# A mixture-of-experts layer on one core: which weight pieces stay in fp32, how far ahead halves are made, and how many blocks a loop turn holds

**Profile.** One profiled execution on the slowest core, in us unless ns is written; L12 is line 12 of the kernel. 1 busy time (PEld: TensorE's weight loads), 2 busy tenths in 40 slices (PEclk: granted clock), 3 DMA queues, 4 the chain that ended last, 5 costly groups with the idle time before them and its releaser, 6 DMA issues.

```text
span 1656.2 us, 19814 instructions
## 1 busy us (share of the span) xinstructions
PE 1562.3 (94%) x6815; PEld 1112.9 (67%) x6815; DVE 1196.1 (72%) x918; ACT 954.0 (58%) x772; POOL 338.3 (20%) x253
## 2 busy tenths in 40 slices
PE   7999999995999999999999999999999999999981
PEld 6997777894776766767667666666757667654441
DVE  3215645648887888878888788887788887767757
ACT  4234435334666676666767666676666666655442
POOL 1000000101111332313233132341313423111110
PEclk9999999997999999999999999999999999999995
DMA  7222123354899999999999999998988989899864
GB/s 235 82 97 77 51 77 120 94 204 172 295 349 349 374 389 371 395 360 361 394 365 392 365 367 374 363 390 361 394 343 365 383 362 392 345 350 356 354 251 179
DMA packets 100715, 492.56 MB, mean 297 GB/s; under 512 B 13472, under 2 KB 37536, under 8 KB 48384
## 3 DMA queue, kind: packets, MB, share of 16 engines
q1 hardware_dynamic: 91792, 471.13, 73.0%
q0 software_dynamic: 8880, 20.86, 3.6%
HBM read 484.86 MB, written 17.56 MB: 303 GB/s over the span
## 4 chain that ended last, share of the span: by engine, by line
PE 78%; DVE 10%; issue 6%; ACT 4%; DMA 2%; DVEq 0%; SPq 0%; ACTq 0%; POOLq 0%
PE ps L1441 13%; PE ps L1442 13%; PE ps L1443 13%; PE ps L1663 9%; PE ps L1664 8%; PE ps L1723 8%; PE ps L1733 5%; PE ps L1633 3%; ACT whi L891 2%; PE ps L1670 2%; DVE gu L1300 2%; DVE wlo L1334 1%; DMA raw<-in_w_down 1%; PE ps L1516 1%; PE ps L1536 1%
## 5 line engine op out<-in xcount | busy, mean ns | idle before, releaser
L1334 DVE TENSOR_TENSOR wlo<-raw,whi 128x2048 fp32r<-128x2048 f32 x329 | 744.2, 2284 | 168.0 <-ACT whi L891 167.7
L891 ACT ACTIVATE whi<-raw 128x2048 fp32r<-128x2048 f32 x329 | 616.7, 1910 | 98.5 <-DMA raw<-in_w_gate_up 36.5
L1441 PE MATMUL ps<-whi,xth 128*128 128x512 f32 x512 | 207.2, 405 | 16.2 <-DVE xtl L1279 11.1
L1442 PE MATMUL ps<-wlo,xth 128*128 128x512 f32 x512 | 202.3, 395 | 0.0
L1443 PE MATMUL ps<-whi,xtl 128*128 128x512 f32 x512 | 202.1, 395 | 0.0
L1663 PE MATMUL ps<-whi,xth 128*128 128x512 f32 x432 | 177.0, 410 | 10.7 <-DVE wlo L1334 10.5
L1664 PE MATMUL ps<-wlo,xth 128*128 128x512 f32 x432 | 169.4, 392 | 0.0
L607 POOL COPY cur_y<-yidx 64x1 int32 (+3 forms) x34 | 47.3, 1391 | 446.8 <-DVE yb L1325 259.1
L1723 PE MATMUL ps<-raw,x_whole 128*64 128x512 f32 x288 | 131.3, 598 | 0.0
L1441 PEld LDWEIGHTS ps<-whi,xth 128*128 128x128 f32 x512 | 97.8, 191 | 47.5 <-issue 17.9
L975 DVE TENSOR_TENSOR wlo<-raw,whi 128x2048 fp32r<-128x2048 f32 x26 | 59.6, 2292 | 93.3 <-ACT whi L700 93.3
(11 more groups left out here) (325 smaller groups left out, 2438.3 us busy)
## 6 DMA issues: line engine op xcount, KB each, us to landing
raw<-in_w_gate_up SPq DMA_DIRECT2D x272, 1024.0 KB, 7.5
raw<-in_w_down SPq DMA_DIRECT2D x136, 1024.0 KB, 7.0
raw<-in_w_in SPq DMA_DIRECT2D x18, 1024.0 KB, 5.0
raw<-y_dram SPq DMA_DIRECT2D x8, 1024.0 KB, 9.1
raw<-in_w_mix_out SPq DMA_DIRECT2D x4, 1024.0 KB, 5.0
x_in<-in_x SPq DMA_DIRECT2D x4, 512.0 KB, 5.3
raw<-in_w_attn_out SPq DMA_DIRECT2D x2, 1024.0 KB, 5.0
raw<-in_w_sgu_out SPq DMA_DIRECT2D x2, 1024.0 KB, 5.1
```

Of the source, the lines that this page charges most:

```text
L891: nc.scalar.activation(whi_b[split_slot(step, j)][:], raw_b[j % RAW_B][:], ACT.Copy).then_inc(high_made, 1)
L1334: nc.vector.tensor_tensor(wlo_b[split_slot(step, j)][:], raw_b[j % RAW_B][:], whi_b[split_slot(step, j)][:].bitcast(F32), ALU.subtract).th ...
L1441: nc.tensor.matmul(out_ap, sta[0], mov[0], start=first, stop=False)
L1442: nc.tensor.matmul(out_ap, sta[0], mov[1], start=False, stop=False)
```

**Old kernel.**

- time, median of 3 (lowest to highest): 1657.79 us (1655.89 to 1658.33)
- the profiled execution's own time: 1657.97 us
- its span: 1656.2 us
- mean granted TensorE clock: 0.977
- TensorE busy: 1562.3 us (94%)
- VectorE busy: 1196.1 us (72%)
- ScalarE busy: 954.0 us (58%)
- GpSimd busy: 338.3 us (20%)
- chain of waits: TensorE, VectorE, ScalarE, DMA: 78%, 10%, 4%, 2%
- in the stretch 1040 to 1140 us: TensorE, VectorE, ScalarE busy: 99.37, 82.00, 65.21 of 100 us
- in the same stretch: DMA share, rate: 0.91, 365 GB/s

**Reference program.**

```python
def clamped_swiglu(gu):
    gate, up = gu[..., 0::2], gu[..., 1::2]
    gate = jnp.minimum(gate, SWIGLU_LIMIT)
    up = jnp.clip(up, -SWIGLU_LIMIT, SWIGLU_LIMIT)
    return gate * jax.nn.sigmoid(SWIGLU_ALPHA * gate) * (up + 1.0)

def moe_ffn(x, w_router, b_router, w_gate_up, b_gate_up, w_down, b_down):
    # logits, top 4 of 32 experts, softmax of the four weights,
    # tokens sorted by expert and padded to blocks of rows
    ...
    def expert_block(args):
        e, xb = args
        hid = clamped_swiglu(xb @ w_gate_up[e] + b_gate_up[e])
        return hid @ w_down[e] + b_down[e]
    ...
```

**Change tried.** Down pieces 10, until now fp32 in the steps of alternating widths, are split like the others; of such a pair of steps only gate/up pieces 2 and 5 of the narrow one stay fp32 (`WHOLE`). The table for two narrow blocks in a row is unchanged. A pair then has 22 split pieces instead of 20, which is no multiple of the 4 buffer pairs, so that a turn of the hardware loop holds two pairs (`GROUP`), and `turns` counts the fp32 pieces' tokens. Halves are made three pieces ahead of the piece in use instead of two (`LOOK`). The bias products contract over 128 rows instead of 64, the lower 64 rows being zeros that GpSimd writes once.

```diff
-IDENT, DIST, ROUTE_CONSTS, LATE_CONSTS = 2, 4, 18, 28
+IDENT, DIST, ZEROED, ROUTE_CONSTS, LATE_CONSTS = 2, 4, 5, 19, 29
 CONSTS = 16 * (3 + GROUPS + 1)
 PAIRS = 12
-WHOLE = {(True, False): (10,), (False, True): (2, 5, 10), (False, False): (4, 6, 9, 11)}
+GROUP, LOOK = 2, 3
+WHOLE = {(False, True): (2, 5), (False, False): (4, 6, 9, 11)}
...
-        selh = at(A0 + 56 * K, [2 * E, P], F32R, "selh")
+        selh = at(A0 + 56 * K, [P, P], F32R, "selh")
...
-        bias = at(B0 + 36 * K, [2 * E, 3 * D], F32R, "bias")
+        bias = at(B0 + 36 * K, [P, 3 * D], F32R, "bias")
...
-        def loop_pair(i):
-            return later(static_step(5), i * (static_step(7).done - static_step(5).done), i * 2 + 5), \
-                later(static_step(6), i * (static_step(8).done - static_step(6).done), i * 2 + 6)
+        def loop_steps(i):
+
+            more = static_step(5 + 2 * GROUP).done - static_step(5).done
+            return [later(static_step(5 + k), i * more, i * (2 * GROUP) + (5 + k)) for k in range(2 * GROUP)]
+
+        def turns(pick, s, i=None):
+
+            def up_to(last):
+                return sum(bool(pick(static_step(b))) for b in range(3, last + 1))
+
+            if i is None:
+                return up_to(s)
+            return i * (up_to(5 + 2 * GROUP) - up_to(5)) + up_to(s)
...
             pool.dma_start(wr[:], w_router[0].rearrange("(k p) e -> p k e", p=P)).then_inc(wr_loaded, 16)
+            step(nc.gpsimd.memset(bias[2 * E:P, :].bitcast(F32), 0.0))
...
-                nc.gpsimd.tensor_copy(dst[is_wide][:, 0:cols], selt[:, bass.ds(e, 1)].broadcast_to((2 * E, cols))).then_inc(signal, 1)
+                nc.gpsimd.tensor_copy(dst[is_wide][:, 0:cols], selt[:, bass.ds(e, 1)].broadcast_to((P, cols))).then_inc(signal, 1)
...
@@ scalar @@
             tokens_high(1, wide(1))
+            loop_high(static_step(1), 2)
             gated(0, wide(0))
...
                 for j in range(PER_E):
-                    ahead(step, j + 2)
+                    ahead(step, j + LOOK)
                     if j == 4:
...
             final = end_step(nb)
-            loop_high(final, 2)
             hidden_high(nb - 1, False)
...
@@ vector @@
                 for j in range(PER_E):
-                    ahead(step, j + 2)
+                    ahead(step, j + LOOK)
                     if j == 0:
                         hidden(s - 1, step.before)
...
-            with dve.Fori(0, PAIRS) as i:
-                a, b = loop_pair(i)
-                block_step(a, i + 1)
-                block_step(b, i + 2)
+            with dve.Fori(0, PAIRS // GROUP) as i:
+                for k, step in enumerate(loop_steps(i)):
+                    block_step(step, i * GROUP + (1 + (k + 1) // 2))
...
@@ tensor @@
             pe.wait_ge(bias_made, 2)
+            pe.wait_ge(pool_made, ZEROED)
...
-            with pe.Fori(0, PAIRS) as i:
-                narrow_step, wide_step = loop_pair(i)
-                block_step(narrow_step, i + 2, i * 2 + 3)
-                block_step(wide_step, None, i * 2 + 4)
+            with pe.Fori(0, PAIRS // GROUP) as i:
+                for k, step in enumerate(loop_steps(i)):
+                    block_step(step, turns(whole_x, 5 + k, i), turns(whole_h, 5 + k, i))
```

More of the change, by code:

```diff
@@ L202, in build @@
         biasr = at(A0 + 119 * K, [2 * E, 3 * D], F32, "biasr")
-        selh = at(A0 + 56 * K, [2 * E, P], F32R, "selh")
[L204 to L207, removed]
+        selh = at(A0 + 56 * K, [P, P], F32R, "selh")
+        seld = at(A0 + 56 * K + 512, [P, P], F32R, "seld")
+        nselh = at(A0 + 58 * K, [P, P], F32R, "nselh")
+        nseld = at(A0 + 58 * K + 512, [P, P], F32R, "nseld")
+        selt = at(A0 + 57 * K, [P, BLOCKS], F32, "selt")
         xgat = at(A0 + 60 * K, [P, D], F32, "xgat")
@@ L501, in _ @@
                 block_step(static_step(s))
-            with sp.Fori(0, PAIRS) as i:
-                for step in loop_pair(i):
+            with sp.Fori(0, PAIRS // GROUP) as i:
+                for step in loop_steps(i):
                     block_step(step)
@@ L680, in _ @@
                 block_step(static_step(s), wide(s + 2))
-            with pool.Fori(0, PAIRS) as i:
-                for step in loop_pair(i):
+            with pool.Fori(0, PAIRS // GROUP) as i:
+                for step in loop_steps(i):
                     block_step(step, step.now)
@@ L786, in _ @@
             act.wait_ge(bias_loaded, 16 * 4)
-            nc.scalar.activation(bias[:], biasr[:], ACT.Copy).then_inc(bias_made, 1)
+            nc.scalar.activation(bias[0:2 * E, :], biasr[:], ACT.Copy).then_inc(bias_made, 1)
             mix_high(N_IN + 7)
@@ L937, in _ @@
                 block_step(static_step(s))
-            with act.Fori(0, PAIRS) as i:
-                for step in loop_pair(i):
+            with act.Fori(0, PAIRS // GROUP) as i:
+                for step in loop_steps(i):
                     block_step(step)
@@ L1348, in _ @@
             tokens_low(1, wide(1))
+            loop_low(static_step(1), 2)
             def block_step(step, narrow):
@@ L1385, in _ @@
             y_sum(nb - 2, yb[0:HALF, :], nb - N_WIDE - 2)
-            loop_low(final, 2)
             hidden_low(nb - 1, False)
@@ L1763, in _ @@
             for s in (1, 2, 3, 4):
-                block_step(static_step(s), 1, s - 2)
-            with pe.Fori(0, PAIRS) as i:
-                narrow_step, wide_step = loop_pair(i)
-                block_step(narrow_step, i + 2, i * 2 + 3)
-                block_step(wide_step, None, i * 2 + 4)
+                block_step(static_step(s), turns(whole_x, s), turns(whole_h, s))
+            with pe.Fori(0, PAIRS // GROUP) as i:
+                for k, step in enumerate(loop_steps(i)):
+                    block_step(step, turns(whole_x, 5 + k, i), turns(whole_h, 5 + k, i))
             for s in (29, 30):
-                block_step(static_step(s), s - 15, s - 2)
+                block_step(static_step(s), turns(whole_x, s), turns(whole_h, s))
             pe.wait_ge(tables_ready, 1)
@@ L1773, in _ @@
             with pe.Fori(31, nb) as e:
-                block_step(end_step(e), e - 15, e - 2)
+                block_step(end_step(e), e + (turns(whole_x, 31) - 31), e + (turns(whole_h, 31) - 31))
             final = end_step(nb)
```

**Predicted.** The prediction took VectorE's work at each step's end, not TensorE's, to bound the alternating blocks. It summed 1657.8 + 13 (13 pairs) - 6 (last narrow steps) to about 1665 us, range 1637 to 1680.

**After the run.** Slower: a run takes 4.6% more time than it did.

| | before | after |
|---|---|---|
| time, median | 1656.95 us (1655.89 to 1658.33) | 1734.51 us (1731.26 to 1735.61) |
| ratio to before | | 1.0464 (95% interval 1.0446 to 1.0482) |
| span of the profiled execution | 1656.2 us | 1733.9 us |
| mean granted TensorE clock | 0.977 | 0.945 |
| TensorE busy | 1562.3 us (94%) | 1557.6 us (90%) |

The account below looks back on a forecast made before the run.

Parts of the forecast that it names:

- the chain of waits that it named: At a step's end in the alternating blocks: piece 8's use frees piece 12's buffers, then VectorE's low half, gate, up, xtl.
- TensorE saves 35 to 45 us on its own work: Alternating blocks, 13 or 14 pairs: split narrow piece 1.9 us less, wide 0.8, a gate/up bias product about 0.25.
- Almost none of it arrives, because a step's end hangs on VectorE: Ends of alternating steps: TensorE's 35 to 45 us mostly lost; after a narrow gate/up it already waits 0.63 us.
- VectorE's row ahead of gate starts 1.0 us later: Narrow gate/up step: piece 12's buffers free at 1021.2, ScalarE's high half ends at 1023.1, against a row start of 1022.10.
- The wide step's end moves 0.5 us later: Step with narrow down pieces: end moves from TensorE's own 10.7 us to gu_read, 0.5 us later; 1.9 us saved becomes waiting.
- A longer wait of TensorE costs only what it lasts: Alternating steps' ends: unstated assumption; the sum has no term for a lower TensorE clock after a wait.
- A pair grows by 1.0 us: Alternating blocks: the later step ends less two bias products (0.5 us) add about 1.0 us per pair, +13 us over 13.
- The narrow steps at the end give 6 us: Last, all narrow steps: two low-half waits per step, about 2.6 us, go; one more low half gives some back; -6 us.
- The prediction's other side: Third piece ahead gives VectorE slack; pairs keep 14 x 1.9 = 27 us, about 1627 us with the tail; faster 0.31.

**Why the prediction had the direction and missed the size.**

The prediction was 1665 us with a range of 1637 to 1680 us; the changed kernel takes 1734.51 us, against 1656.95 us before. It was right that the kernel gets slower, and wrong by a factor of more than ten in how much (7 us forecast, 78 us measured). The loss starts in the chain of waits that it named. It made the delay along this chain too small, and it gave no price to the lower clock that follows TensorE's longer waits.

**The main cause.** With halves made three pieces ahead, VectorE takes the low half of the next block's first piece before it reads the gate/up sums of the block just done (the calls `gate` and `up`), and before the tokens' low half that the next step needs. The high half that this low half needs can be made only after TensorE has used the first down piece, and in ScalarE's queue it stands behind `fold`, which prepares a narrow block's sums for VectorE, and behind the tokens' high half. So this low half comes late, and all that the next step waits for stands behind it in VectorE's queue. Going back to two ahead, with the down pieces still split, takes the changed kernel from 1734.5 to 1649.0 us. Keeping three ahead and moving only VectorE's gate, up and tokens' low half in front takes it to 1624.3 us, and doing the same in ScalarE's queue as well to 1584.5 us, with the same instructions. ScalarE's order alone makes it slower, 1760.3 us. The queue's order is the cause, not the work added: with the down pieces back in fp32 and three ahead the kernel still takes 1714.0 us. VectorE stood idle 2.47 us for that low half (until 1147.80 us) while the sums that it could have read had been complete since 1144.9 us. The Trainium skill, "PSUM — Partial Sum Buffer", section "Engine vs sequencer instructions", says that the queues of ScalarE and VectorE are strictly first in, first out; the trace agrees with this idle time.

**Step by step.**

- *TensorE saves 35 to 45 us on its own work.* Right. From the gate/up bias products to the down ones a narrow step takes 12.68 us instead of 13.78 and a wide one 9.05 instead of 11.09: 3.1 us per pair, 41 us over 13 pairs.
- *Almost none of it arrives, because a step's end hangs on VectorE.* Right, and the runs bear it out. With two ahead, splitting the down pieces or not makes no difference (1649.0 and 1648.9 us).
- *VectorE's row ahead of gate starts 1.0 us later.* This term failed in size: the row was 2.4 us later (8.36 us after the start of the narrow bias products, 6.00 before). The sum let ScalarE make the high half of the next block's first piece as soon as its buffer came free. But three ahead also puts the high half of the last down piece (11) before fold, and that piece's weights land late, since its raw buffer has held fp32 piece 5 until TensorE used it. ScalarE waited 1.35 us for them, and fold and the tokens' high half stood behind: fold started 2.36 us later than before.
- *The wide step's end moves 0.5 us later.* Also too small: from its gate/up bias products to the next step it took 12.64 us instead of 11.74, 0.9 us later.
- *A longer wait of TensorE costs only what it lasts.* The sum rests on this without saying it, and it is the largest single miss: the cost of the clock stood at nothing. The waits, mostly 3.0 to 4.5 us, are followed by a granted clock of 0.50, and matmuls of the next step start 0.43 us apart instead of 0.23. Without waits (both queues reordered) the gate/up parts take 19.54 and 23.08 us; after the waits they take 21.24 and 24.80 us, some 25.99. That is 1.7 us more per narrow step and 1.7 to 2.9 us more per wide one.
- *A pair grows by 1.0 us.* It grew by 76.60 - 70.14 = 6.46 us. The chain through VectorE is 2.4 + 0.9 = 3.3 us of it, from the start of the gate/up bias products to the next step, so that the shorter bias products are counted in it. The other 3.1 us are longer gate/up parts, 41 us over 13 pairs. The matmuls there show what lengthened them: in the 13 pairs 195 of them start 0.40 to 0.46 us behind the one before, about 0.2 us more than the usual 0.227, which is 39 us together; the kernel before has none. No run kept the waits and held the clock up, so this share is counted from the rows and not shown by an experiment.
- *The narrow steps at the end give 6 us.* Nearly right in size: they gave 5.2 us, 2.2 over the first four and 3.0 in the fifth, and not in the way forecast. The waits for low halves there did go, 2.6 us in a step. A wait for the tokens' low half came in their place, 3.4 us ahead of the second of them, with the granted clock at 0.50 behind it, and 0.6 us ahead of the others.

The two misses add up: the chain took 3.3 us per pair where the sum had 1.0, which is 30 us over 13 pairs, and the clock 41 us where it had nothing. The prediction's other side was that the third piece ahead gives VectorE slack and the saving stays, about 1627 us. That needed gate and up to stand ahead of the new halves; with that order the kernel takes 1584.5 us.

**What to carry to other kernels.**

When halves or loads are made one piece further ahead, write down what each in-order queue then does first: a look-ahead that waits for a buffer or a landing must not stand before the work that the next step's start depends on. Put the step's critical work at the first point where its input exists, and the look-ahead behind it; here that was worth 150 us with not one instruction less. And when a new wait on TensorE is forecast, price it with the clock that is granted after it: here a wait of 1.7 us cost only itself, and one of 3 to 4 us cost about another 1.5 to 2.9 us each time.

**What the runs showed of the hardware that was not expected.**

- Waits of TensorE of 1.7 us left the granted clock at 1.00. Every one of the changed kernel's waits between two steps of the alternating blocks, 2.95 us and more, was followed by a stretch at 0.50 (1.2 GHz), in which 512-column matmuls start 0.43 us apart; it costs about 1.5 to 2.9 us per wait. Waits in between went either way: with two ahead the one of 2.3 us was followed by it, and with only VectorE's order altered five of twelve waits of 1.95 to 2.62 us were.
- Contracting the bias products over 128 rows (half of them zeros) instead of 64 was faster: four of them and the way to the next instruction take 0.92 us (1139.44 to 1140.36) instead of 1.13 us (1016.10 to 1017.23), and the kernel with only this and the longer loop is 6.8 us faster than the kernel before, ratio 0.9958 (0.9941 to 0.9974). How the 6.8 us divide between the two was not measured.
- VectorE at 94% busy is no bound here: in the fastest kernel, 1584.5 us, TensorE is busy 100.00 of the 100 us from 740 us on beside it.
